# Hybrid decoder step on 8 cores: pool sums on VectorE, memory products placed elsewhere, FFN input normalised once, gate and up in pairs, stores issued after the loads

### What is the reference?

```python
u = rmsnorm(x) @ w_in                       # q latent | kv latent | rotary key | pooling channels
o_lat = latent attention of group A         # 4 heads; causal over the prompt, or over 1024 past tokens
# group B: trailing windows 2, 4, 8, 16 of 128 channels each
outs.append((hi[..., sl] - lo) / cnt - xf[..., sl])      # mean of the window minus the token
y = jnp.einsum('btgc,gcd->btgd', m, w_pool).reshape(B, T, C) * pool_scale
x = x + jnp.concatenate([o_mla, pool_y], -1) @ w_out     # (1024 x 1024)
# memory: 256 tokens, 4 heads of 256; mk and mv of the prompt are outputs too
m = rmsnorm(mem); mk, mv = m @ w_mk, m @ w_mv
x = x + mem_attend(rmsnorm(x), mk, mv, w_xq, w_xo)
h = rmsnorm(x)                                           # D_FF = 2816
x = x + (silu(h @ w_gate) * (h @ w_up)) @ w_down
y = rmsnorm(x)
```

### Which lines change?

- The pool sums move from GpSimd to VectorE, ahead of the split of chunk out 0. The cached pool rows are loaded into a buffer of their own, and GpSimd copies them in; it also copies the pool outputs out.
- VectorE's splits and its parts of the sample's softmax come in another order; ScalarE takes copies of the scores and of the turned memory (`turned_memory`) from VectorE.
- `own_memory` is cut into four products and moves from the FFN into the memory attention.
- The activation tables are loaded by `preload_act_table` ahead of their use.
- In the FFN the first four gu chunks use the input as before, and their result is scaled by `rstd`; for the other 18 the input is scaled once (`hn`) and split anew. SiLU, the product with up, and its split are made for two chunks at a time.
- The float32 chunks: 7 of gu before; 5 of gu and 2 of down after.
- The five small stores are issued by GpSimd once the last weight chunk has landed.

```diff
-WHOLE_PIECES = [("gu", j) for j in range(2, NF, 3)]
+WHOLE_PIECES = [("gu", j) for j in range(2, NF, 4)] + [("down", i) for i in (1, 4)]
@@ gpsimd
-            gp.wait_ge(sem("up_scaled"), 2)
-            gp.wait_ge(sem("cache_pool_in"), 16)
-            src = upB
-            for lvl, dst in enumerate((w2, w4, w8, w16)):
...
-            gp.dma_start(outs["pool_p"], upB[:, :, BEFORE + OWN - NST:BEFORE + OWN]).then_inc(sem("stored"), 16)
-            gp.dma_start(outs["pool_s"], upB[:, :, UB - NST:UB]).then_inc(sem("stored"), 16)
-            gp.wait_ge(sem("c_own"), KR)
-            gp.dma_start(outs["kv"], c_own[:, :, :]).then_inc(sem("stored"), 16)
-            gp.wait_ge(sem("kr_own"), 1)
-            gp.dma_start(outs["kr"], kr_own[0:RP, :]).then_inc(sem("stored"), 16)
+            gp.tensor_copy(upB[:, :, BEFORE + OWN:UB - 1], pool_kept[:, :, :]).then_inc(sem("pool_placed"), 1)
...
+            gp.wait_ge(sem("mkv_out"), 2)
+            arrived(gp, "end", 3)
             gp.dma_start(outs["mkv"], mkv[:, :, :]).then_inc(sem("stored"), 16)
+            gp.dma_start(outs["kv"], c_own[:, :, :]).then_inc(sem("stored"), 16)
+            gp.dma_start(outs["kr"], kr_own[0:RP, :]).then_inc(sem("stored"), 16)
+            gp.dma_start(outs["pool_p"], pool_out[:, 0]).then_inc(sem("stored"), 16)
+            gp.dma_start(outs["pool_s"], pool_out[:, 1]).then_inc(sem("stored"), 16)
@@ tensor
+            def own_memory(part, m):
+
+                whole(ps[:, 3, m * 2 * P + part * P:m * 2 * P + (part + 1) * P],
+                      [(mT[:, k, m * P:(m + 1) * P], own_w[:, k, part * P:(part + 1) * P]) for k in range(KD)]).then_inc(sem("own_made"), 1)
...
             pairs_of_tiles("xq", XQ_BANKS, h_2, upper, (sem("h_lo"), 2), False, lambda: mean_square(1, 0))
+
+            pe.wait_ge(sem("own_kept"), 2)
+            pe.wait_ge(sem("mT"), KD)
+            for m in range(MB):
+                own_memory(0, m)
...
+            pe.wait_ge(sem("own_kept"), 3)
+            own_memory(1, 0)
             turn_probabilities(0)
...
             ins.then_inc(sem("mem_scores_s"), 1)
+            own_memory(1, 1)
             turn_probabilities(1)
...
-                if j >= 4:
-                    pe.wait_ge(sem("gu_normed"), j - 3)
+                if j >= 8 and j % 2 == 0:
+                    pe.wait_ge(sem("hidden"), j // 2 - 3)
+                if j == NORMED_LATER:
+                    pe.wait_ge(sem("hn_lo"), 2)
+                x, x_2 = (hT, h_2) if j < NORMED_LATER else (hn, hn_2)
...
-                if j in (6, 9):
-                    pe.wait_ge(sem("own_kept"), 3)
-                    own_memory((j - 6) // 3)
@@ vector
+            dve.wait_ge(sem("pool_placed"), 1)
+            src = upB
+            for lvl, dst in enumerate((w2, w4, w8, w16)):
+                d, s1 = 1 << lvl, 2 ** (lvl + 1) - 1
+                settled() if lvl else dve.wait_ge(sem("up_scaled"), 2)
+                step(dve.tensor_tensor(dst[:, lvl:, s1:], src[:, lvl:, s1:], src[:, lvl:, s1 - d:UB - d], ALU.add))
+                src = dst
...
             split("out", 0)
...
-            def normed(j):
...
-                dve.tensor_tensor(gu_n[:, j % 2], bank(GU_BANKS[j % 4], 2 * NT, 2), over(rstd[:, :], 2), ALU.mult).then_inc(sem("gu_normed"), 1)
...
-                dve.tensor_tensor(hf[:, j % 2, :], sg[:, j % 2, :], gu_n[:, j % 2, 1, :], ALU.mult).then_inc(sem("hidden"), 1)
+            for i in (0, 1):
+                half = slice(4 * i, 4 * i + 4)
+                dve.tensor_tensor(hn[:, half, :], hT[:, half, :], over(rstd[:, :], 4), ALU.mult).then_inc(sem("hn"), 1)
...
+                up = gu_n[:, p, 1] if p < NORMED_LATER // 2 else ps[:, GU_BANKS[p % 4], 2 * NT:4 * NT].rearrange("p (j t) -> p j t", j=2)
+                dve.tensor_tensor(hidden_at(p), sg[:, p % 2], up, ALU.mult).then_inc(sem("hidden"), 1)
```

More of the change, by code:

```diff
@@ L219, in build, with hidden_at @@
         oT = pair_at(consts, C_MASK, KD * NT, "p (k t) -> p k t", k=KD)
-        late = consts[:, C_MASK + KD * NT:C_MASK + KD * NT + 8 * NT].rearrange("p (b t) -> p b t", t=NT)
-        gu_n, sg, hf = late[:, 0:4, :].rearrange("p (b i) t -> p b i t", b=2), late[:, 4:6, :], late[:, 6:8, :]
+        hn_2 = pair_at(xg_place, 0, KD * NT, "p (k t) -> p k t", k=KD)
+        late = xg_place[:, KD * NT:(KD + 8 + 4 + 4 + 4) * NT].rearrange("p (b t) -> p b t", t=NT)
+        gu_n = late[:, 0:8, :].rearrange("p (b i j) t -> p b i j t", b=2, i=2)
+        sg, hf, hf_kept = (late[:, c:c + 4, :].rearrange("p (b j) t -> p b j t", b=2) for c in (8, 12, 16))
+        hn = xsq
+        NORMED_LATER = 4
+        KEPT_PAIRS = [i for name, i in WHOLE_PIECES if name == "down"]
+        def hidden_at(p):
+            return hf_kept[:, KEPT_PAIRS.index(p)] if p in KEPT_PAIRS else hf[:, p % 2]
         y = x1
@@ L598, in _ @@
             last_use(ins)
+            pe.wait_ge(sem("mem_scaled"), MB)
+            pe.wait_ge(sem("c_row"), 1)
+            turn_memory(0)
+            turn_memory(1)
             pe.wait_ge(sem("p_row"), 1)
@@ L726, in _ @@
             pairs_of_tiles("xo", XO_BANKS, oT, upper, (sem("oT_lo"), 3), False)
+            for i in (0, 1):
+                pe.wait_ge(sem("residual"), 3 + i)
+                for m in range(4 * i, 4 * i + 4):
+                    pe.matmul(ps[:, DOWN_BANKS[i], m % 4 * NT:(m % 4 + 1) * NT], ident, x2[:, m, :], start=m % 4 == 0, stop=False, skip_group_check=True)
             for j in range(NF):
-                if ("gu", j) in WHOLE_PIECES:
+                whole_piece = ("gu", j) in WHOLE_PIECES
+                if whole_piece:
                     arrived(pe, "gu", j)
@@ L748, in _ @@
                     mean_square(3, 1)
-                if j in (6, 9):
-                    pe.wait_ge(sem("own_kept"), 3)
-                    own_memory((j - 6) // 3)
-            pe.wait_ge(sem("mkv_out"), 1)
-            for m in range(KD):
-                pe.matmul(ps[:, DOWN_BANKS[m // 4], m % 4 * NT:(m % 4 + 1) * NT], ident, x2[:, m, :], start=m % 4 == 0, stop=False, skip_group_check=True)
             for name, i, n in CHUNKS[INDEX["down", 0]:]:
-                ready(name, i)
+                whole_piece = (name, i) in WHOLE_PIECES
                 rows = max(n // D, 1)
-                w = weight(name, i, rows)
+                if whole_piece:
+                    arrived(pe, name, i)
+                    pe.wait_ge(sem("hidden"), i + 1)
+                    w = whole_weight(name, i, rows)
+                else:
+                    ready(name, i)
+                    w = weight(name, i, rows)
                 for row in range(rows):
                     j = {"down": 2 * i + row, "last": NF - 4 + i, "end": NF - 1}[name]
-                    pe.wait_ge(sem("hidden_lo"), j + 1)
+                    if not whole_piece:
+                        pe.wait_ge(sem("hidden_lo"), j // 2 + 1 - sum(2 * k < j for k in KEPT_PAIRS))
                     m0 = i * KD // 4 if name == "end" else 0
@@ L765, in _ @@
                         c = m % 4 * NT
-                        ins = three(ps[:, DOWN_BANKS[m // 4], c:c + NT], at(w, ALL, row, slice((m - m0) * P, (m - m0 + 1) * P)), at(hh, ALL, j),
-                                    False, j == NF - 1)
+                        out, cols = ps[:, DOWN_BANKS[m // 4], c:c + NT], slice((m - m0) * P, (m - m0 + 1) * P)
+                        if whole_piece:
+                            ins = pe.matmul(out, w[:, row, cols], hf_kept[:, KEPT_PAIRS.index(i), row, :], start=False, stop=False, skip_group_check=True)
+                        else:
+                            ins = three(out, at(w, ALL, row, cols), at(hh, ALL, j), False, j == NF - 1)
                 last_use(ins)
@@ L906, in _ @@
             residual_root(0, 1)
+            act.preload_act_table(ACT.Exp)
             for i in (0, 1):
@@ L945, in _, with normed_hi @@
             residual_root(1, 3)
[L947 to L958, removed]
+            act.preload_act_table(ACT.Silu)
+            def normed_hi():
+                for i in (0, 1):
+                    act.wait_ge(sem("hn"), i + 1)
+                    copy(hn_2[0][:, 4 * i:4 * i + 4, :], hn[:, 4 * i:4 * i + 4, :]).then_inc(sem("hn_hi"), 1)
+            normed_hi()
+            for p in range(NF // 2 + 1):
+                if p < NF // 2:
+                    if p < NORMED_LATER // 2:
+                        act.wait_ge(sem("gu_normed"), p + 1)
+                        gate = gu_n[:, p, 0]
+                    else:
+                        used(act, "gu", 2 * p + 1)
+                        gate = bank(GU_BANKS[p % 4], 2 * NT, 2)
+                    if p >= 2:
+                        act.wait_ge(sem("hidden"), p - 1)
+                    act.activation(sg[:, p % 2], gate, ACT.Silu).then_inc(sem("gated"), 1)
+                if p and p - 1 not in KEPT_PAIRS:
+                    act.wait_ge(sem("hidden"), p)
+                    copy(hh[0][:, 2 * p - 2:2 * p, :], hidden_at(p - 1)).then_inc(sem("hidden_hi"), 1)
```

(96 more changed lines are left out.)

76 lines of the change are left out of this document (36 added, 40 removed).

### What does the profiler show before the change?

How to read it: one execution, slowest core, us unless ns; L and a number is a source line. 1 busy time by engine, 2 the same in 40 slices (tenths; PEclk the granted TensorE clock), 3 DMA queues, 4 the chain that set the end, 5 groups by cost and what they waited for, 6 DMA issues and landing times.

```text
span 265.2 us, 7861 instructions; the slowest of 8 cores (253.6 to 265.2 us)
## 1 busy us (share of the span) xinstructions
PE 202.7 (76%) x3253; PEld 178.0 (67%) x3253; DVE 197.1 (74%) x262; ACT 67.9 (26%) x167; POOL 23.8 (9%) x29
## 2 busy tenths in 40 slices
PE   0099967998495398676959968669999999987681
PEld 0056866494355398576738767669999989987671
DVE  0399669879969504985985996847668499999983
ACT  0391353375410023222313200321111122110012
POOL 2124010007950000000000000000000000000000
PEclk9999999999957559979968998775999999999996
DMA  5899999999998959999990199999999999996001
GB/s 110 285 307 332 341 328 312 353 339 342 336 156 117 260 152 287 315 330 350 349 399 12 25 328 315 313 358 347 336 330 350 329 319 355 337 367 257 5 2 40
DMA packets 12580, 71.75 MB, mean 271 GB/s; under 512 B 2112, under 2 KB 2928, under 8 KB 5248
## 3 DMA queue, kind: packets, MB, share of 16 engines
q1 hardware_dynamic: 11616, 66.38, 77.2%
q0 software_dynamic: 784, 3.82, 4.3%
q10 hardware_dynamic: 144, 1.05, 1.2%
HBM read 70.56 MB, written 0.67 MB: 269 GB/s over the span
## 4 chain that ended last, share of the span: by engine, by line
PE 50%; DVE 15%; issue 13%; DMA 12%; POOL 4%; SPq 3%; ACT 2%; DVEq 0%; ACTq 0%; POOLq 0%
PE ps L404 11%; PE ps L743 11%; DMA ring<-in_w_uqr 10%; DVE ring L990 10%; PE ps L391 8%; PE ps L392 7%; PE ps L393 7%; POOL res_place L348 2%; SPq L290 1%; DMA ring<-in_w_end 1%; POOL pm L356 1%; SPq L296 1%; PE ps L755 1%; PE ps L532 1%; PE ps L597 1%
## 5 line engine op out<-in xcount | busy, mean ns | idle before, releaser
L990 DVE TENSOR_TENSOR ring<-ring 128x2048 bf16<-128x2048 f32 (+5 forms) x59 | 135.2, 2358 | 7.3 <-DMA ring<-in_w_kv 6.1
L391 PE MATMUL ps<-h_hi,ring 128*128 128x65 bf16 x304 | 33.4, 203 | 2.8 <-DVE h_lo L996 2.8
L392 PE MATMUL ps<-h_lo,ring 128*128 128x65 bf16 x304 | 33.4, 201 | 2.2 <-issue 2.2
L393 PE MATMUL ps<-h_hi,ring 128*128 128x65 bf16 x304 | 33.4, 201 | 0.9 <-issue 0.9
L391 PEld LDWEIGHTS ps<-h_hi,ring 128*128 128x128 bf16 x304 | 30.8, 105 | 3.1 <-issue 3.0
L393 PEld LDWEIGHTS ps<-h_hi,ring 128*128 128x128 bf16 x304 | 30.2, 103 | 2.8 <-issue 2.8
L392 PEld LDWEIGHTS ps<-h_lo,ring 128*128 128x128 bf16 x304 | 30.2, 104 | 1.0 <-issue 0.8
L743 PE MATMUL ps<-res_place,ring 128*128 128x65 f32 x224 | 28.9, 292 | 2.3 <-issue 2.3
L743 PEld LDWEIGHTS ps<-res_place,ring 128*128 128x128 f32 x224 | 28.1, 207 | 2.4 <-issue 2.4
L391 PE MATMUL ps<-past_place,ring 128*128 128x65 bf16 (+1 forms) x240 | 23.1, 193 | 4.9 <-DVE ring L990 3.1
L391 PEld LDWEIGHTS ps<-past_place,ring 128*128 128x128 bf16 x240 | 22.0, 99 | 6.1 <-issue 6.1
(11 more groups left out here) (269 smaller groups left out, 496.0 us busy)
## 6 DMA issues: line engine op xcount, KB each, us to landing
ring<-in_w_gu SPq DMA_DIRECT2D x22, 1024.0 KB, 10.7
ring<-in_w_down SPq DMA_DIRECT2D x9, 1024.0 KB, 11.3
ring<-in_w_out SPq DMA_DIRECT2D x4, 1024.0 KB, 19.8
ring<-in_w_xq SPq DMA_DIRECT2D x4, 1024.0 KB, 25.7
ring<-in_w_mk SPq DMA_DIRECT2D x4, 1024.0 KB, 20.2
ring<-in_w_mv SPq DMA_DIRECT2D x4, 1024.0 KB, 10.8
ring<-in_w_xo SPq DMA_DIRECT2D x4, 1024.0 KB, 14.4
x_place<-in_x SPq DMA_DIRECT2D x4, 513.0 KB, 10.8
```

What stands on the lines that cost most here:

```text
L391: pe.matmul(out, lh, rh, start=start, stop=False, skip_group_check=True)
L392: pe.matmul(out, lh, rl, start=False, stop=False, skip_group_check=True)
L393: return pe.matmul(out, ll, rh, start=False, stop=stop, skip_group_check=True)
L990: dve.tensor_tensor(lo, x, hi, ALU.subtract).then_inc(sem("weights_split"), 1)
```

### What were the times without the change?

| | |
|---|---|
| median of 3 runs | 270.37 us (264.95 to 271.06) |
| profiled execution: time | 266.7 us |
| its span, slowest core | 265.2 us (cores 253.6 to 265.2) |
| PE busy | 202.7 us, 76% |
| DVE busy | 197.1 us, 74% |
| ACT, POOL busy | 67.9 us, 23.8 us |
| moved by DMA | 71.75 MB, mean 271 GB/s |

### What happened to the run time?

Change in run time: -3.9%.

The kernel after takes 255.3 us (median of 5 runs, 254.27 to 259.06) where the kernel before takes 266.3 us in the same series (median of 5). The ratio is 0.9605, with a 95% interval of 0.9553 to 0.9657: 9 to 12 us faster. In a second series, beside the experiments, it took 251.08 us against 267.75 us, ratio 0.9447 (0.9338 to 0.9555). In some runs the cores of one die or of both show a lower granted clock and the time is longer; the ratios leave these runs out, the medians don't.

A forecast was written before the change was run, and what follows sets the result against it. It took DMA crowded by small stores, holding up TensorE, and VectorE in the FFN as bounds; 5 + 1 - 2 + 8 = 12 us off 270.37 gave 258 us, predicted as 257.5 us, range 249 to 266.

The forecast's parts named there:

- The FFN, 8 us: Gate, up and down stage: lighter VectorE work about 6 us, TensorE losing 7 us of own products; counted together as 8 us.
- In the FFN VectorE is the limit: FFN at 245 us: DMA done, TensorE idle two fifths of the time, VectorE still working off 9.04 us of splits.
- the 7 us of TensorE's products: FFN: TensorE loses 7 us of own memory products, counted within the 8 us, not added to VectorE's 6 us.
- The stores, 5 us: Middle, from 75 us: issuing the small stores last removes most of TensorE's 6.88 us wait, say 5 us.
- The pool sums, 1 us: Middle: GpSimd's pool sums become shorter VectorE passes; four splits precede the out product anyway, so only about 1 us gained.
- The products' cost in the memory attention, 2 us: Between xq and the memory scores: own memory products go into waits there, with 2 us charged for poor fits.
- The other side of the forecast: Whole kernel: weight loads pace the FFN, long wait stays, stores outrun the final norm; about 271 us; within 2% chance 0.11.

### Why the time was forecast well and the FFN was not

The main cause of the gain is that the own memory products left the FFN, where TensorE set the pace. (The own memory products are a core's own columns of the memory keys and values; the FFN is the stage of the gate, up and down products.) Moved alone, on top of the kernel before, they took the time to 258.93 us against 267.75 us (ratio 0.9707, interval 0.9488 to 0.9927), where the whole change took it to 251.08 us in the same series (ratio 0.9447), and shortened the FFN from 90.1 to 81.3 us on the median core. Put back into the finished kernel, they made the FFN 90.7 us long again. The second cause lies ahead of the FFN. The kernel with everything changed there and the FFN work of before took 249.39 us, 3 to 4% less than the one with the products alone moved, so this part was worth about as much in that series. From the kernel before to the one after, the median core gained 3.9 us by the end of the memory attention and 8.3 us in the FFN. Of that part only the small stores were tried singly: issued early again, they made the out product end 5 us later. The pool sums, VectorE's order and the activation tables have no share of their own measured.

The forecast was 257.5 us; its sum took 12 us off 270.37 us, the first median of before, which makes 258.4 us. Measured were 11.0 us off 266.3 us, so the base was 4 us high and the gain 1 us. The nearness of the total is partly luck, as the largest term had its size for a wrong reason. The sum had four terms.

**The FFN, 8 us: the size held, the cause was wrong.** The prediction said "In the FFN VectorE is the limit", and expected about 6 us from lighter work there (the input scaled once, two chunks at a time) and from two down chunks that need no split. This step failed. With VectorE's FFN of before put back and the products left out of it, the kernel took 249.39 us against 251.08 us for the full change in the same series. With no float32 chunk in down, the FFN took 81.5 us, as in the full change (81.8 us). And with the own products left in the FFN, VectorE's lighter work didn't shorten it either (90.7 us against 90.1 us before). VectorE's relief was real, 74.26 us busy in the stage against 69.11 us, and brought nothing that was measured. The 8 us were right in size by luck.

What misled was the end of the trace of before: the loads done, and VectorE splitting without a break. That backlog had come from TensorE. VectorE runs a fixed program in which the scaling of a chunk waits for TensorE's product and stands ahead of the next split. The waits of core 6 of the kernel before, in its FFN (total, times, longest), show it:

```profile
DVE consts L1245 <- PE ps L743: 12.8, 4, 6.0
```

VectorE lost 12.8 us in waiting for TensorE's float32 chunks, and then the splits were late. With only the own products moved, and VectorE's program as it was, all its waits for gate-up chunks came to at most 4.8 us on any core, where they had been 8.1 to 16.2 us. The busy times of whole FFNs, first of that core of the kernel before, then of core 6 of the kernel after (start and end, length, busy PE, PEld, DVE, ACT, POOL, clock, DMA share, GB/s), give the order of the engines:

```profile
159.80:249.30 89.50, 81.47 (x1514) 79.30 (x1513) 73.79 (x98) 14.77 (x50) 0.56 (x1) 0.91 0.84 284
```

```profile
158.50:238.70 80.20, 71.94 (x1466) 70.75 (x1463) 68.75 (x58) 10.12 (x27) 2.74 (x5) 0.91 0.94 322
```

TensorE was the busiest, 81.47 of 89.5 us, and lost 9.5 us where the stage lost 9.3 us, at the same clock of 0.91. The two pairs of own products, about 3.6 us each, are 7.2 us of that; what the rest is isn't settled. After the change the DMA share is 0.94: the loads are now close to setting the pace, which is a limit on any further relief. It fits that the FFN took 81.3 to 81.9 us in four kernels without the products in it, whether the median granted clock from 160 to 240 us was 0.83 or 0.97. In the kernel before the loads were done about 13 us ahead of the end of the stage (249.3 us), in the kernel after about 6 us ahead of it (238.7 us). The same two cores, before and after, in stretches of 5 us:

```profile
235.00:240.00 5.00, 3.23 (x59) 3.24 (x60) 5.00 (x4) 0.00 (x0) 0.00 (x0) 0.67 0.24 74
240.00:245.00 5.00, 5.00 (x161) 4.92 (x159) 5.00 (x4) 0.00 (x0) 0.00 (x0) 0.99 0.01 3
```

```profile
225.00:230.00 5.00, 5.00 (x84) 5.00 (x81) 4.36 (x3) 0.00 (x0) 0.00 (x0) 1.00 0.96 336
230.00:235.00 5.00, 5.00 (x170) 5.00 (x167) 5.00 (x5) 0.00 (x0) 0.49 (x1) 1.00 0.51 184
```

The prediction did name the 7 us of TensorE's products. It folded them into the 8 us as if VectorE would cap them.

**The stores, 5 us: the place was right, the size isn't settled.** The prediction read a wait of 6.88 us without a releaser, on the slowest core, as work held up behind small stores. With the stores issued early again in the finished kernel, the out product ended at 98.8 us on the median core, against 93.4 to 94.2 us in three kernels beside it without them; the kernel took 257.81 us, where two kernels of that series with the stores last and another FFN took 251.27 and 252.17 us. From the kernel before to the one after, though, that milestone moved by 2.7 us only (95.9 to 93.2 us), the pool sums included, and in the kernel before core 7, which lost only 0.5 us to such waits, took 263.0 us, 2.2 us less than the slowest. So taking the long wait off one core does not by itself take 5 us off the kernel.

The 72 core traces show what a core loses. From the first part of the mixer output to the end of the out product, the 48 with the stores last took 15.0 to 18.1 us. Of the 24 with early stores 11 took 16.2 to 18.1 us and 13 took 20.3 to 27.6 us. These 13 had a wait of TensorE of 1.0 to 7.5 us there and a granted clock of 0.57 to 0.75, where the other 11 had 0.80 to 1.00. Six of the 48 had 0.64 to 0.66 without such a wait, and took 17.4 to 18.1 us. So the loss is a wait and, with it, work at a lower clock, and the lower clock alone doesn't reach 20 us. Part of the waiting is plain: on one core the first mk chunk landed late, and TensorE waited 5.0 us for it. The other waits have no releaser in the profile, up to 6.9 us in the kernel before and 7.5 us where only the products had been moved; in the 48 traces with the stores last none at that place is above 1.2 us. Elsewhere such waits stand without early stores too (3.85 us in the mk product of the kernel after). What TensorE lacked then isn't shown. The Trainium skill ("Runtime: NRT & Kernel Launch", Instruction fetch mechanics) says that a sequencer fetches its instructions through a DMA queue of its own; by that, crowded DMA engines could starve it, and no run here isolates this.

**The pool sums, 1 us: not isolated.** The first part of the mixer output is ready at 77.0 us on the median core, against 78.7 us before, and that fits the 1 us. VectorE's sums take 3.1 us (60.98 to 64.12 us) where GpSimd took 11.3 us (61.15 to 72.47 us), but VectorE's own four splits stand in the same stretch, as the prediction had said. The length of the first pass agrees with the Trainium skill ("VectorE: DVE Perf Modes", The TRN2 errata), which gives a float32 tensor_tensor of N columns as (N+151)/0.96 ns: the estimate by that for 380 columns is 553 ns, and the trace has 560 ns.

**The products' cost in the memory attention, 2 us: not seen.** With them alone moved, the stretch from the out product to the end of xo was 63.3 us against 65.1 us; with them taken out of it again it was 64.1 us, against 63.6 and 61.5 us in two traces of the full change. Three kernels of the same series as the 64.1 us, with the products in the stretch, had 63.6, 65.2 and 65.9 us. No cost shows above the 2 us by which such stretches differ, and one below that isn't excluded. They probably fell into TensorE's waits, but no trace was taken apart for it.

**The other side of the forecast** (no gain, the loads pacing the FFN, the stores running past the final norm) didn't happen. The loads come close to pacing it, but only once TensorE has lost its 7 us; and the five stores each land within 2.0 to 3.1 us of their issue on the slowest core, before the last output is stored.

### What carries over to other kernels?

An engine that works without a break at the end of a stage may be working off a backlog that another engine caused: look at its waits earlier in the stage, and compare the busy times of whole stages, before taking it for the limit. Work that nothing in a stage waits for is better moved out of a stage that TensorE paces and into an earlier stage's waits: here 7 us of products cost less than the 2 us of spread there. Small stores of short rows are better issued when no load is on its way that the next stage waits for; here they cost the median core 5 us in one comparison.

### What did the hardware show that was not expected?

- Four stores of 141 KB in all, in the middle of the loads, held the DMA share at about 1 (1.03 and 0.93) while the rate was only 103 GB/s (kernel before, 75 to 80 us) and 108 GB/s with the stores put back, against 333 GB/s in the kernel after.
- A float32 chunk takes TensorE 3.60 us at the full clock (2.4 GHz) and 6.88 or 7.06 us at a granted clock of 0.51 and 0.50, which is 1.2 GHz. On the slowest core of the kernel after, both slow ones follow a wait of TensorE (of 2.37 and 2.70 us), as does the one of 6.30 us in the kernel before (2.34 us), and the first stands in a stretch with a granted clock of 0.51:

```profile
170.00:175.00 5.00, 2.40 (x73) 2.18 (x69) 5.00 (x6) 0.52 (x2) 0.00 (x0) 1.00 0.99 349
175.00:180.00 5.00, 4.92 (x26) 4.92 (x27) 5.00 (x5) 0.28 (x1) 0.00 (x0) 0.51 1.06 339
```

- GpSimd took 2.87 us for an addition of 380 float32 columns that VectorE makes in 0.56 us, five times as long. A pass of 256 columns took 0.68 us on GpSimd and 0.43 us on VectorE, so the factor isn't constant, and spans of GpSimd are rough in the profile. The Trainium skill ("GPSIMD Engine Reference", opening section) has VectorE roughly twice as fast for such work; where the two differ the measurement decides.
